# One backbone step in fp32: two modulation parts before a layer, four inside the samples' pass

**Profiler page.** The page is one execution under the profiler, slowest core; times in us unless marked ns, Lnnn a source line. Parts: engine busy times, 40 slices in busy tenths (PEclk is TensorE's granted clock), DMA queues, the critical chain, the costliest instruction groups (busy, mean ns, idle before and its releaser), DMA issues.

```text
span 3075.6 us, 42797 instructions
## 1 busy us (share of the span) xinstructions
PE 2609.6 (85%) x14564; PEld 2048.7 (67%) x14564; DVE 2243.0 (73%) x4292; ACT 1272.5 (41%) x2320; POOL 1284.4 (42%) x966
## 2 busy tenths in 40 slices
PE   5799789866799999999969888883679999999996
PEld 1466664316688888888857666432568888888885
DVE  0335564548699999999893644657869999999998
ACT  0333232216454554545443333211645455555453
POOL 0554522007444444444437455201744444444441
PEclk5799899859999999999989999996999999999998
DMA  9743458685799999999965243772589989999994
GB/s 326 245 147 109 144 169 279 220 310 150 284 370 370 374 358 368 356 374 350 369 235 187 98 142 137 233 242 105 160 294 374 371 346 356 370 363 374 350 367 187
DMA packets 263434, 842.73 MB, mean 274 GB/s; under 512 B 34640, under 2 KB 106000, under 8 KB 225680
## 3 DMA queue, kind: packets, MB, share of 16 engines
q1 hardware_dynamic: 178480, 567.09, 52.2%
q0 software_dynamic: 73728, 268.47, 21.7%
q10 hardware_dynamic: 11104, 5.82, 0.7%
HBM read 805.09 MB, written 39.95 MB: 275 GB/s over the span
## 4 chain that ended last, share of the span: by engine, by line
issue 35%; DVE 25%; DMA 18%; POOL 9%; DVEq 6%; ACT 3%; PE 2%; ACTq 1%; POOLq 1%; SPq 0%; PEldq 0%; PEld 0%
DMA raw<-in_experts 14%; POOL wlo L672 8%; DVE wlo L1997 8%; DVE u L1747 6%; DVEq L2030 5%; DVE u L1986 4%; DVE u L2008 4%; DMA raw<-in_w_ada 3%; DVE u L2018 3%; ACT whi L1001 2%; PE acc L1156 1%; DVEq L1992 1%; ACTq L1089 1%; DVE u L1989 1%; PE aux L1493 0%
## 5 line engine op out<-in xcount | busy, mean ns | idle before, releaser
L678 POOL DMA_INDIRECT u<-in_u_rows,rowid x256 | 474.9, 1855 | 914.2 <-DVE u L1747 734.3
L1997 DVE TENSOR_TENSOR wlo<-raw,whi 128x1024 fp32r<-128x1024 f32 x512 | 624.9, 1222 | 131.2 <-ACT whi L1001 94.8
L1507 PE MATMUL aux<-lt_hi,whi 128*128 128x256 f32 x2048 | 607.2, 297 | 85.3 <-DVE wlo L1997 83.4
L1001 ACT ACTIVATE whi<-raw 128x1024 fp32r<-128x1024 f32 x512 | 536.8, 1049 | 198.5 <-DMA raw<-in_experts 198.1
L1507 PE MATMUL aux<-lt_lo,whi 128*128 128x256 f32 x2048 | 589.7, 288 | 0.0
L1507 PE MATMUL aux<-lt_hi,wlo 128*128 128x256 f32 x2048 | 589.6, 288 | 0.0
L1507 PEld LDWEIGHTS aux<-lt_hi,whi 128*128 128x128 f32 x2048 | 401.6, 196 | 150.4 <-DVE wlo L1997 132.0
L672 POOL TENSOR_TENSOR wlo<-raw,whi 128x1024 fp32r<-128x1024 f32 x144 | 356.3, 2485 | 269.9 <-ACT whi L827 269.8
L1519 PE MATMUL acc<-whi,bt_hi 128*128 128x512 f32 x1024 | 404.1, 395 | 12.7 <-DVE bt_lo L2027 12.6
L1507 PEld LDWEIGHTS aux<-lt_lo,whi 128*128 128x128 f32 x2048 | 402.2, 196 | 2.9
L1507 PEld LDWEIGHTS aux<-lt_hi,wlo 128*128 128x128 f32 x2048 | 402.8, 197 | 0.0
(11 more groups left out here) (211 smaller groups left out, 3759.2 us busy)
## 6 DMA issues: line engine op xcount, KB each, us to landing
raw<-in_experts SPq DMA_DIRECT2D x256, 1024.0 KB
raw<-in_w_ada SPq DMA_DIRECT2D x96, 512.0 KB, 5.6
gmat<-u SPq DMA_DIRECT2D x32, 1024.0 KB, 5.1
z<-gmat SPq DMA_DIRECT2D x32, 1024.0 KB, 8.5
raw<-in_w_gate SPq DMA_DIRECT2D x24, 1024.0 KB, 5.1
raw<-in_w_gate SPq DMA_DIRECT2D x48, 512.0 KB, 4.5
raw<-in_w_in SPq DMA_DIRECT2D x16, 1024.0 KB, 6.2
raw<-in_peer_wq SPq DMA_DIRECT2D x16, 1024.0 KB, 5.2
```

Source lines behind the costliest of these rows:

```text
L678: pool.indirect_dma_start(UROWS[:, j % UBUF, :], None, a["u_rows"], bass.IndirectOffsetOnAxis(ap=ROWID[:, j:j + 1], axis=0))\
L1001: act.activation(whi[:, i % SLOTS], raw[:, i % SLOTS], ACT.Copy).then_inc(expert_hi, 1)
L1507: mm = pe.matmul(b[:, 0:TS], w[:, slot, c * P:(c + 1) * P], x[:, c, :], start=(c == 0 and i == 0), stop=(c == KC - 1 and i == 2))
L1997: dve.tensor_tensor(wlo[:, i % SLOTS], raw[:, i % SLOTS], whi[:, i % SLOTS].bitcast(F32), ALU.subtract)\
```

**Timings so far.**

| what | before |
|---|---|
| median of 3 runs | 3063.01 us |
| the profiled execution (its span) | 3075.6 us |
| PE busy | 2609.6 us (85%) |
| DVE busy | 2243.0 us (73%) |
| ACT busy | 1272.5 us (41%) |
| POOL busy | 1284.4 us (42%) |
| moved by DMA | 842.73 MB, mean 274 GB/s |
| of the chain that ended last: DMA raw<-in_w_ada | 3% |
| w_ada units loaded | 96, 5.6 us from issue to landing |

**Task.**

```python
def adaln(cvec, w_ada, b_ada):
    m = jax.nn.silu(cvec) @ w_ada + b_ada
    return [t[:, None, :] for t in jnp.split(m, 6, axis=-1)]

def trunk_layer(x, cvec, ...):
    shift1, scale1, gate1, shift2, scale2, gate2 = adaln(cvec, w_ada, b_ada)
    h = rmsnorm(x, g_attn) * (1 + scale1) + shift1
    zf, zq, zk, zv, zp = jnp.split(h @ w_in, IN_SPLITS, axis=-1)
    ...
    gf, ga, gp = jnp.split(jax.nn.sigmoid(h @ w_gate + b_gate), 3, axis=-1)
    x = x + gate1 * ((gf * branch_f + ga * branch_a + gp * branch_p) @ w_out)
    h2 = rmsnorm(x, g_ffn) * (1 + scale2) + shift2
    x = x + gate2 * peer_ffn(h2, peer_wq, peer_keys, peer_u, peer_v)
    return x, state
```

**Modification.** Only parts 0 and 1 (`EARLY = 2`) are computed in front of a layer, 16 units in the ring `raw`. The other 32 units of `w_ada` are loaded into four slots of their own (`ADA`) and multiplied one by one behind units of the samples' pass: part 2 behind the second half of w_in, parts 3, 4, 5 behind the three gates' units. Their accumulator stands in the ring between those of the passes, and each part is turned to columns in a small bank of its own. The rows of gate1 and gate2 are stored apart, later. In the load queue, the bias tables are built from SyncE's queue (16 transfers) instead of ScalarE's, and the constants and caches of the attention stand behind 8 and 12 units of w_in instead of 4. ScalarE squares the input before it evacuates the first modulation.

```diff
@@ -77,6 +77,17 @@
...
+ADA_AT = {}
+for _p, _u in ((2, U_IN + KC), (3, U_GF), (4, U_GP), (5, U_GA)):
+    for _k in range(KC):
+        ADA_AT[_u + _k] = (_p, _k)
+ADA_ORDER = sorted(ADA_AT)
+MODS_AT = {U_GF + 3: ("ada", 2), U_GF + 5: ("gate", 0), U_GP: ("ada", 3), U_GA: ("ada", 4), U_WA + 2: ("ada", 5)}
+EARLY = 2
+ADA_SLOTS = 4
 STEPS = HEADS * NB
...
@@ -207,6 +225,8 @@
...
         MODR = part(8704, 2 * D, r=("p (s n) -> p s n", dict(s=2)))
+        MODB = part(14848 + 6144, 2 * D, r=("p (s n) -> p s n", dict(s=2)))
+        ADA = part(14848, ADA_SLOTS * D, r=("p (s n) -> p s n", dict(s=ADA_SLOTS)))
         GTB = part(0, NB * D, r=("p (t n) -> p t n", dict(t=NB)))
...
@@ -516,16 +538,33 @@
...
                         else:
-                            sp.wait_ge(ada_used, 6 * KC - 2 + u)
+                            sp.wait_ge(ada_used, EARLY * KC - 2 + u)
+                        for s in (0, 1):
+                            if u - 2 + s in ADA_AT:
+                                part_of_modulation(u - 2 + s)
                         sp.dma_start(raw[:, u % SLOTS:u % SLOTS + 2, :], source(i)).then_inc(pair_landed[u // 2 % 2], 16)
+                def part_of_modulation(u):
+                    (p, k), i = ADA_AT[u], ADA_ORDER.index(u)
+                    if l or i >= ADA_SLOTS:
+                        sp.wait_ge(part_used, l * len(ADA_ORDER) + i + 1 - ADA_SLOTS)
+                    v = a["w_ada"][bass.ds(l, 1)].rearrange("o (k p) n -> p (o k) n", p=P)
+                    sp.dma_start(ADA[:, i % ADA_SLOTS, :], v[:, k, p * D:(p + 1) * D]).then_inc(part_landed[i % ADA_SLOTS], 16)
                 pairs(U_IN, U_IN + 4, weights(a["w_in"], 0))
+                if l == 0:
+                    sp.wait_ge(bias_rows_stored, 16)
+                    for n in range(DEPTH):
+                        for h in range(HEADS):
+                            src = bass.AP(tensor=bias_rows.tensor, offset=(n * HEADS + h) * GRID * RB + 4 * 31 + 15,
+                                          ap=[[RB - 1, GRID], [31, 7], [1, GRID]])
+                            sp.dma_start(toeplitz[n, :, h, :].rearrange("q (r k) -> q r k", r=7), src).then_inc(toeplitz_stored, 16)
+                pairs(U_IN + 4, U_IN + 8, weights(a["w_in"], 0, 2))
                 sp.wait_ge(layer_free, l + 1)
-                for t, src in ((dft_s, "dft_s"), (pool_s, "pool_s")):
-                    sp.dma_start(t, a[src]).then_inc(sconst_landed, 16)
                 sp.wait_ge(toeplitz_stored, 16 * DEPTH * HEADS)
-                sp.wait_ge(mods_ready, l + 1)
+                sp.wait_ge(mods_ready, l * 6 + EARLY)
                 sp.dma_start(KCT, a["cache_k"][bass.ds(l, 1)].rearrange("o p c n -> (o p) c n")).then_inc(att_landed, 16)
...
@@ -535,17 +574,22 @@
...
-                sp.dma_start(GTB, a["b_gate"][bass.ds(l, 1), 0:1, :].to_broadcast([P, NB, D])).then_inc(bgate_landed, 16)
                 sp.dma_start(VC.rearrange("p (h d) -> p h d", h=HEADS),
                              a["cache_v"][bass.ds(l, 1)].rearrange("o h k d -> (o k) h d")).then_inc(att_landed, 16)
-                pairs(U_IN + 4, U_IN + 8, weights(a["w_in"], 0, 2))
-                pairs(U_IN + 8, U_GF, weights(a["w_in"], UW))
-                sp.wait_ge(rows_ready, l + 1)
-                for g in range(2):
+                pairs(U_IN + 8, U_IN + 12, weights(a["w_in"], UW))
+                for t, src in ((dft_s, "dft_s"), (pool_s, "pool_s")):
+                    sp.dma_start(t, a[src]).then_inc(sconst_landed, 16)
+                pairs(U_IN + 12, U_GF, weights(a["w_in"], UW, 2))
+                sp.dma_start(GTB, a["b_gate"][bass.ds(l, 1), 0:1, :].to_broadcast([P, NB, D])).then_inc(bgate_landed, 16)
+                def store_gates(g):
+                    sp.wait_ge(rows_ready, l * 2 + g + 1)
                     sp.dma_start(gate_rows[bass.ds(l, 1), g].rearrange("o s (k p) -> (o s k) p", p=P), gate_r[:, g, :]).then_inc(rows_stored, 16)
                 pairs(U_GF, U_WF, weights(a["w_gate"], 0))
...
                 pairs(U_GP, U_GP + 4, weights(a["w_gate"], 2 * UW))
+                store_gates(0)
                 sp.wait_ge(gtb_free, l * 2 + 1)
...
@@ -852,11 +898,13 @@
...
                         act.drain().then_inc(z_ready, 1)
+                        modulation(l, 2)
                     for kind, j in BESIDE[i] + BESIDE[i + 1]:
...
                     if u in (U_WF, U_WP, U_WA):
+                        modulation(l, 3 + (U_WF, U_WP, U_WA).index(u))
                         sigmoid((U_WF, U_WP, U_WA).index(u))
...
@@ -1067,31 +1115,18 @@
...
-            for p in range(6):
+            act.dma_start(X[:, 0, :], a["x_prompt"]).then_inc(x_landed, 16)
+            act.dma_start(X[:, 1:3, :], a["x_sample"].rearrange("(b p) n -> p b n", p=P)).then_inc(x_landed, 16)
+            columns(0)
+            for t, src in ((iota, "iota"), (mask, "mask"), (dft_c, "dft_c")):
+                act.dma_start(t[:], a[src]).then_inc(const_landed, 16)
+            rb = a["rel_bias"].rearrange("l h r c -> (l h) (r c)")
+            act.dma_start(bias_rows, rb.rearrange("n (o c) -> n o c", o=1).to_broadcast([DEPTH * HEADS, GRID, RB]))\
+               .then_inc(bias_rows_stored, 16)
+            squares_prompt(0)
+            squares(0)
+            for p in range(EARLY):
                 modulation(0, p)
-                if p == 0:
-                    act.dma_start(X[:, 0, :], a["x_prompt"]).then_inc(x_landed, 16)
-                    act.dma_start(X[:, 1:3, :], a["x_sample"].rearrange("(b p) n -> p b n", p=P)).then_inc(x_landed, 16)
-                elif p == 1:
-                    rb = a["rel_bias"].rearrange("l h r c -> (l h) (r c)")
-                    act.dma_start(bias_rows, rb.rearrange("n (o c) -> n o c", o=1).to_broadcast([DEPTH * HEADS, GRID, RB]))\
-                       .then_inc(bias_rows_stored, 16)
-                elif p == 2:
-                    columns(0)
-                    act.wait_ge(bias_rows_stored, 16)
-                    for n in range(DEPTH):
-                        for h in range(HEADS):
-                            src = bass.AP(tensor=bias_rows.tensor, offset=(n * HEADS + h) * GRID * RB + 4 * 31 + 15,
-                                          ap=[[RB - 1, GRID], [31, 7], [1, GRID]])
-                            act.dma_start(toeplitz[n, :, h, :].rearrange("q (r k) -> q r k", r=7), src).then_inc(toeplitz_stored, 16)
-                elif p == 3:
-                    squares_prompt(0)
-                    squares(0)
-                    for t, src in ((iota, "iota"), (mask, "mask"), (dft_c, "dft_c")):
-                        act.dma_start(t[:], a[src]).then_inc(const_landed, 16)
             for l in range(DEPTH):
...
@@ -1114,36 +1149,37 @@
...
+            def turned(n, p):
+                pe.wait_ge(modr_ready, n * 24 + 4 * p + 4)
+                b = bank("ada", n, p)
+                for j in range(KC):
+                    mm = pe.transpose(b[:, 2 * j:2 * j + 2], (MODR if p < EARLY else MODB)[0:2, p % 2, j * P:(j + 1) * P], ident[0:2, 0:2])
+                mm.then_inc(modr_used, 1)
+                pe.drain().then_inc(aux_done, 1)
+            def conditioned(n, p, k, w, used):
+                use = ACC_USE["ada", n, p]
+                if k == 0:
+                    open_acc(use)
+                for q in range(4):
+                    mm = pe.matmul(accum(use)[32 * q:32 * q + 2, 0:QB], cond[:, :, k], w[:, q * QB:(q + 1) * QB],
+                                   start=(k == 0), stop=(k == KC - 1))
+                if k == KC - 1:
+                    pe.drain().then_inc(acc_done, 1)
+                    mm = pe.drain()
+                mm.then_inc(used, 1)
             def modulation(n):
-                def turned(p):
-                    pe.wait_ge(modr_ready, n * 24 + 4 * p + 4)
-                    b = bank("ada", n, p // 3) if p % 3 == 0 else aux[AUX_USE["ada", n, p // 3] % 2]
-                    for j in range(KC):
-                        at = (p % 3) * 2 * KC + 2 * j
-                        mm = pe.transpose(b[:, at:at + 2], MODR[0:2, p % 2, j * P:(j + 1) * P], ident[0:2, 0:2])
-                    mm.then_inc(modr_used, 1)
-                    if p % 3 == 2:
-                        pe.drain().then_inc(aux_done, 1)
-                for p in range(6):
+                for p in range(EARLY):
                     for k in range(KC):
                         i = p * KC + k
-                        pe.wait_ge(ada_landed[i % SLOTS], n * (16 * 6 * KC // SLOTS) + 16 * (i // SLOTS + 1))
-                        use = ACC_USE["ada", n] + p
-                        if k == 0:
-                            open_acc(use)
-                        for q in range(4):
-                            mm = pe.matmul(accum(use)[32 * q:32 * q + 2, 0:QB], cond[:, :, k], raw[:, i % SLOTS, q * QB:(q + 1) * QB],
-                                           start=(k == 0), stop=(k == KC - 1))
-                        if k == KC - 1:
```

(127 more changed lines are left out.)

**Predicted.** The prediction took the modulation in front of a layer as bound by loads and TensorE as the busy engine in the samples' pass. It summed -49 -38 -12 +30 = -69 us, from 3063 to 2994 us, range 2962 to 3024 us.

**Outcome.** Change in run time: -1.1%.

| what | before | after |
|---|---|---|
| median (4 runs each) | 3063.17 us | 3029.69 us |
| the profiled execution (its span) | 3075.6 us | 3024.9 us |
| PE busy | 2609.6 us | 2585.5 us |
| moved by DMA | 842.73 MB | 842.75 MB |

The ratio is 0.989, with a 95% interval of 0.9864 to 0.9916: the kernel became 33.5 us faster, a little under half of the 69 us forecast. The two profiled executions differ by 50.7 us. At layer 1's second set of prompt columns, before the last expert phase, they differ by 39.6 us (2058.16 and 2018.57 us); the other 11 us arose in a phase that the change doesn't touch and are not explained here.

The account below looks back on a forecast made before the run.

Parts of the forecast that it names:

- The front of layer 0: Modulation in front of layer 0: bound by loads, so the 32 units of w_ada that leave it save 49 us.
- In front of layer 1: Modulation before layer 1: VectorE chooses experts beside the loads; its 41.7 us wait for turned parts nearly vanishes, saving 38 us.
- The reordered constants: Early in w_in, as 120 to 130 us, where TensorE is busy 2.73 us of 10: 12 us saved over both layers.
- 64 riding units at 0.47 us: Samples' pass: 64 units on busy TensorE, priced from four waiting units that took 1.88 us, cost 30 us.
- 8 us for columns and ring: Samples' pass: turning eight parts and the accumulator's ring, tighter with one more tenant, add perhaps 8 us.
- the stage at 0.98: Samples' pass: TensorE taken as busy 63.2 of 70 us at clock 0.98, with DMA at 0.34.
- The idle tenth: Samples' pass: a tenth of the stage is idle and takes in some 8 us of the added work.
- The way to a slower kernel: Samples' pass starved by SyncE's queue: 2.5 us a riding unit, kernel near 3125 us; chance of slower by over 0.2% 0.04.

**Why the forecast had the direction and missed the size.**

A riding unit, or rider, is here one of the 32 units of w_ada a layer that are multiplied behind units of the samples' pass. The main cause of the measured gain: 32 of 48 units of w_ada left the DMA-bound stretch in front of each layer. With all six parts put back in front and nothing else undone, the first modulated column came at 95.7 us instead of 44.9 us, the stretch from the prompt's first modulated columns to the first one-hot row of the expert stage, which holds layer 1's modulation, took 256.6 us instead of 217.4 us, and the kernel was 15 us faster than the one before instead of 34 us. Why the gain is no larger: the samples' passes, in which those units now ride, became 30.9 and 33.1 us longer (from ScalarE's evacuation of w_in's first half to its first square behind w_out), which returns 64 of the roughly 100 us won.

Point by point:

- *The front of layer 0 is bound by loads, and 32 units are worth 49 us.* Right: the first modulated column comes 50.8 us earlier than with all parts in front, and 53.8 us earlier than in the kernel before.
- *In front of layer 1 VectorE's own work hides a part, 38 us are left.* Right: 39.2 us. After the change VectorE, choosing experts, no longer waits for the turned parts (41.7 us before), and TensorE waits 14.6 us for VectorE.
- *The reordered constants bring 12 us over both layers.* The size is about right, the place only in part: with that order alone the kernel is 15 us faster (8 to 22). The holes early in w_in gave 5.2 us in layer 0 (from the first modulated column to ScalarE's evacuation of w_in's first half 39.1 us instead of 44.3); 3.1 us had come before that column, and by the first one-hot row it was 13.6 us. Of that 6.6 us were left at the start of layer 1, behind an expert phase that the order doesn't touch, and layer 1 added under 1 us up to the end of its samples' pass (7.2 us).
- *64 riding units at 0.47 us, 8 us for columns and ring, less 8 us of idle time: 30 us net.* This step failed: it is 63 us against the run with all parts in front and 64 us against the kernel before, 1.0 us a rider. With the measured terms the sum is -51 -39 -15 +63 = -42 us, where the medians say -34 (26 to 42). The 0.47 us was taken from four units that stood behind each other; a rider stands alone between matmuls of another kind. In the second half of w_in it costs 0.79 us (a unit every 3.51 us instead of 2.72). In the gates, where small matmuls already break the stream, it costs almost 0.6 us (a unit every 5.92 to 5.96 us instead of 5.37). 8 units at 0.79 and 24 at 0.6 are 21 us a layer, 42 us in all, not 30, an estimate from these two places. Shortening 24 riders a layer to two columns gave back only 9.4 and 7.2 us, and doubling all 32 cost 14.9 and 10.3 us: the multiplying itself is 0.3 to 0.5 us, about as forecast, and the break comes on top of it (0.34 us in w_in).
- *The other 22 us* are not isolated one by one. The granted clock in the two gate stretches of layer 0 was 0.97 before and 0.94 and 0.92 after; 0.03 of 103.6 us is 3.1 us of full speed lost before, 0.06 of 59.95 and 0.08 of 63.37 us are 8.7 us after, so at most some 5 to 6 us a layer, an estimate from those rows that takes all of the lower clock for lost time (in layer 1, with 1.00 and 0.97 before and 0.97 and 0.92 after, it is 5 us). The forecast put nothing for it: it took the stage at 0.98. TensorE's waits in that stage grew by 2 us. The remaining few us a layer (four parts turned to columns and two drains for each) were not measured alone. The idle tenth that was to take in 8 us took in little that shows: most of it is TensorE standing behind a merge on VectorE, which comes at its own time. Moving two turned columns three units away from the merges changed next to nothing (the samples' passes took 244.8 and 246.0 us, where the changed kernel has 246.5 and 245.9), as the stop only moved to the next instruction.
- *The way to a slower kernel: SyncE's queue starves the pass.* It did not. With 56 of 64 riding loads left out, the passes were 1.7 and 3.2 us shorter, and the kernel took 0.9906 of the time of the kernel before, where the changed one takes 0.989.

The clock's two levels show here as 0.50 and 1.00 of 2.4 GHz. In the kernel after, TensorE stood 4.9 us behind the merge before 231.56 us and was granted 0.50 from about 228 to 238 us:

```profile
231.56 0.90 PE L1370 MATMUL aux<-ident,u 128*128 128x128 f32 x3 [4.91 <-DVE modc L1627]
```

```profile
core 0: us, PE busy (x) PEld busy (x) DVE busy (x) ACT busy (x) POOL busy (x), PEclk, DMA share, GB/s
228.00:238.00 10.00, 6.26 (x18) 4.76 (x19) 8.24 (x15) 1.65 (x3) 2.37 (x1) 0.50 0.53 153
```

The Trainium skill, TensorE: Matmul & The Clock Gate (Part 1, "What's actually happening"), has the same two states, 4/8 and 8/8, set by how busy the engine has been; the trace agrees.

A possible reason why a rider costs more than its columns: the same page (Part 2, "Step-by-step: what each phase is for") says that back-to-back matmuls hide the drain of one behind the fill of the next, while an isolated one cannot. That a rider with two columns still costs 0.34 us is compatible with it. Whether the fill and drain, the change of operand kind or the change from 128 output rows to two makes that 0.34 us, no run here tells.

**What to carry to other kernels.**

Work moved out of a load-bound front into a stage whose DMA has time to spare is not free when that stage's matmul engine is busy: price it where it will stand, alone between foreign matmuls, from a place in the trace where such a break already exists, and add the break (0.3 us here) to the columns. Even that gave two thirds of the price here (42 of 64 us). Grouping riders, several units behind one break, is what the numbers point to; that was not tried. Idle time of an engine takes in extra work only if the idle time isn't a wait for another engine at a fixed moment.

**What the runs showed that was not expected.**

- The riders' loads did cost in one place: from ScalarE's evacuation of w_in's first half to that of its second half 4.5 and 5.7 us (30.8 and 31.9 us with them, 26.3 and 26.2 us when 56 of the 64 were left out), at a DMA share near 0.9 in 80 to 120 us. TensorE's pace was the same, 3.5 us a unit; ScalarE, which waits for the next weights first, came to the evacuation later. The gates then took back all but 1.7 and 3.2 us.
- Four matmuls of 256 columns into four row groups of one accumulator take 379 ns each at the higher clock, and the records of all four lie within 0.61 us. The Trainium skill, TensorE: Matmul & The Clock Gate (Part 3, "Measured speedup vs the span model"), reports small matmuls in separate strips of the array running beside each other (2.38 times as fast for three of 32 output rows). The trace agrees in that the next instruction starts 0.54 us after the first of the four; how long one alone would hold the engine was not measured.
- The stop of TensorE behind a merge on VectorE is there in the kernel before, in the changed one and in the one with two parts turned later (4.1, 4.9 and 5.8 us at its longest), whatever stands first behind it.
